# Strassen's seven half-size products in five output projections of a two-block model

### What does this kernel compute?

```python
# first block (attention and state-space branches merged): y is 512 x 1024
x = x + gate * (y @ w_out)
# sgu layers 0 and 3: s * silu(z) is L x 2048, w_out 2048 x 1024
def sgu_mixer(h, w_in, gain, w_s, b_s, w_out):
    ...
    s = u * mixed.reshape(bsz, length, SGU_WIDTH)
    return (s * jax.nn.silu(z)) @ w_out
# rwkv layer 1: w_out is 1024 x 1024
    return (out * jax.nn.silu(z)) @ w_out
# mla layer 2: o_l * silu(z_l) is 512 x 2048
            x = x + gate * ((o_l * jax.nn.silu(z_l)) @ mla_w_out[j])
# in sgu layer 0 and rwkv layer 1 the context has the same product
                ctx = ctx + c_gate * sgu_mixer(hc, *sgu_args)
```

### Which lines change?

Five of the six `Residual` stages become `StrassenResidual`. Weights and inputs are split in halves: output features (tile p and tile p + 4), input tiles (first and second half) and tokens. Each pair of output tiles then takes seven products of half the input tiles and half the tokens (256 columns, or 384 where latent and context tokens are taken together) instead of eight. The sums of weight tiles are made on VectorE in SBUF for each pair; the five sums of inputs once per stage, two on VectorE and three on GpSimd. Each product is added to one or two quarters of x with the gate or its negative. The host lays each weight tile beside the one 4 further (`tile_pairs`), so that one transfer brings a pair. The places where the stages are made:

```diff
+def tile_pairs(w):
+
+    t = tiles(w)
+    n, p, words = t.shape
+    return t.reshape(2, n // 2, p, words).transpose(1, 2, 0, 3).reshape(n // 2, p, 2 * words)
...
-        Residual(chip, "w_out1", KD, lambda k: merged[:, k], part(2, 0)),
+        StrassenResidual(chip, "w_out1", merged, [(x_lat, part(2, 0), TL)], A_WORK, A_HL),
...
+    parts = [(chip.view(A_XL, KD, TL), gate[0], TL), (chip.view(A_XC, KD, TC), gate[1], TC)]
...
-            Residual(chip, f"w_sgu_out{layer}", KG, lambda k: s[:, k, 0:TL], gate[0], *ctx)]
+            StrassenResidual(chip, f"w_sgu_out{layer}", s, parts[:2 if nt == 6 else 1], SGU_V + KG * T, A_HL)]
...
-            Residual(chip, "w_mla_out", MH, lambda k: o[:, k], modulated(chip, layer, 2)[0])]
+            StrassenResidual(chip, "w_mla_out", o, [(chip.view(A_XL, KD, TL), modulated(chip, layer, 2)[0], TL)], MLAW, A_HL)]
...
-            Residual(chip, "w_rwkv_out", KD, lambda k: y[:, k, TC:T], gate[0], lambda k: y[:, k, 0:TC], gate[1])]
+            StrassenResidual(chip, "w_rwkv_out", y, [(chip.view(A_XC, KD, TC), gate[1], TC), (chip.view(A_XL, KD, TL), gate[0], TL)],
+                             A_WORK, A_WORK + 5 * KD // 2 * T // 2)]
```

The new stage:

```diff
+class StrassenResidual(Stage):
+    ORDER = (2, 5, 4, 3, 1, 6, 7)
+    A_SUMS = {2: ((1, 0), (1, 1), ALU.add), 5: ((0, 0), (0, 1), ALU.add), 1: ((0, 0), (1, 1), ALU.add),
+              6: ((1, 0), (0, 0), ALU.subtract), 7: ((0, 1), (1, 1), ALU.subtract)}
+    A_ORDER = (2, 5, 1, 6, 7)
+    A_PLAIN = {3: (0, 0), 4: (1, 1)}
+    B_SUMS = {4: ((1, 0), (0, 0), ALU.subtract), 3: ((0, 1), (1, 1), ALU.subtract), 1: ((0, 0), (1, 1), ALU.add),
+              6: ((0, 0), (0, 1), ALU.add), 7: ((1, 0), (1, 1), ALU.add)}
+    B_DVE, B_POOL = (4, 3), (1, 6, 7)
+    B_PLAIN = {2: (0, 0), 5: (1, 1)}
+    RESULTS = {1: ((0, 0, 1), (1, 1, 1)), 2: ((1, 0, 1), (1, 1, -1)), 3: ((0, 1, 1), (1, 1, 1)), 4: ((0, 0, 1), (1, 0, 1)),
+               5: ((0, 0, -1), (0, 1, 1)), 6: ((1, 1, 1),), 7: ((0, 0, 1),)}
+
+    def __init__(self, chip, name, y, parts, b_at, a_at):
+
+        super().__init__(chip)
+        self.kt = y.shape[1]
+        self.half = self.kt // 2
+        self.w = Weights(chip, name, KD // 2, 2 * self.kt * P)
+        self.y, self.t = y, y.shape[2] // 2
+        self.b_sums = {n: chip.view(b_at + i * self.half * self.t, self.half, self.t) for i, n in enumerate(self.B_SUMS)}
+        self.a_sums = {n: chip.view(a_at + i * self.half * P, self.half, P) for i, n in enumerate(self.A_SUMS)}
+        assert b_at + 5 * self.half * self.t <= A_END and (a_at + 5 * self.half * P <= A_W or a_at >= A_WORK)
+        self.pieces = [[], []]
+        self.negated = []
+        at = 0
+        for i, (x, gate, n) in enumerate(parts):
+            minus = chip.view(A_SMALL + 8 * i, KD)
+            self.negated.append((minus, gate))
+            first = 0
+            while first < n:
+                j = (at + first) // self.t
+                width = min(n - first, self.t * (j + 1) - at - first)
+                self.pieces[j].append((x[:, :, first:first + width], {1: gate, -1: minus}, slice(at + first - self.t * j, at + first - self.t * j + width)))
+                first += width
+            at += n
+        self.a_ready, self.b_ready, self.b_pool, self.summed, self.added = (
+            chip.sem(name + "_" + n) for n in "a_ready b_ready b_pool summed added".split())
+
+    def b(self, k, j):
+        return self.y[:, self.half * k:self.half * k + self.half, self.t * j:self.t * j + self.t]
+
+    def a(self, p, i, k):
+        return self.w.view(p % 2, 4, self.half * P)[:, 2 * i + k].rearrange("p (k m) -> p k m", m=P)
+
+    def sync(self, sp):
+        self.w.load(sp)
+
+    def gpsimd(self, pool):
+        for n in self.B_POOL:
+            first, second, op = self.B_SUMS[n]
+            self.nc.gpsimd.tensor_tensor(self.b_sums[n], self.b(*first), self.b(*second), op).then_inc(self.b_pool, 1)
+
+    def tensor(self, pe):
+        for p in range(KD // 2):
+            self.w.landed(pe, p // 2, p % 2)
+            for i, n in enumerate(self.ORDER):
+                if n in self.A_SUMS:
+                    pe.wait_ge(self.a_ready, 5 * p + self.A_ORDER.index(n) + 1)
+                    w = self.a_sums[n]
+                else:
+                    w = self.a(p, *self.A_PLAIN[n])
+                if n in self.B_PLAIN:
+                    x = self.b(*self.B_PLAIN[n])
+                else:
+                    x = self.b_sums[n]
+                    if p == 0 and n in self.B_DVE:
+                        pe.wait_ge(self.b_ready, self.B_DVE.index(n) + 1)
+                    if p == 0 and n in self.B_POOL:
+                        pe.wait_ge(self.b_pool, self.B_POOL.index(n) + 1)
+                if p > 0:
+                    pe.wait_ge(self.added, 7 * (p - 1) + i + 1)
+                products(self.nc, self.chip.bank(i, self.t), [(w[:, k], x[:, k]) for k in range(self.half)]).then_inc(self.summed, 1)
+            pe.drain().then_inc(self.w.used(p % 2), 1)
+
+    def vector(self, dve):
+        v = self.nc.vector
+
+        def a_sum(p, n):
+            first, second, op = self.A_SUMS[n]
+            self.w.landed(dve, p // 2, p % 2)
+            v.tensor_tensor(self.a_sums[n], self.a(p, *first), self.a(p, *second), op).then_inc(self.a_ready, 1)
+
+        def b_sum(n):
+            first, second, op = self.B_SUMS[n]
+            v.tensor_tensor(self.b_sums[n], self.b(*first), self.b(*second), op).then_inc(self.b_ready, 1)
+
+        def add(p, i, n):
+            dve.drain()
+            dve.wait_ge(self.summed, 7 * p + i + 1)
+            for half, j, sign in self.RESULTS[n]:
+                m = p + KD // 2 * half
+                for x, gates, cols in self.pieces[j]:
+                    last = v.scalar_tensor_tensor(x[:, m], self.chip.bank(i)[:, cols], gates[sign][:, m:m + 1], x[:, m], ALU.mult, ALU.add)
+            last.then_inc(self.added, 1)
+
+        a_sum(0, 2)
+        a_sum(0, 5)
+        for n in self.B_DVE:
+            b_sum(n)
+        for n in (1, 6, 7):
+            a_sum(0, n)
+        for minus, gate in self.negated:
+            v.tensor_scalar(minus, gate, -1.0, None, ALU.mult)
+        for p in range(KD // 2):
+            for i, n in enumerate(self.ORDER):
+                add(p, i, n)
+                if n in self.A_SUMS and p + 1 < KD // 2:
+                    a_sum(p + 1, n)
+
+
```

More of the change, by code:

```diff
@@ L196, in prepare @@
                                    tiles(w_in[:, G0 + D:G0 + 2 * D]), tiles(g["w_o_att"][0])], 2)
-    a["w_out1"] = tiles(g["w_out"][0])
+    a["w_out1"] = tile_pairs(g["w_out"][0])
     up = tiles(g["w_up"][0])
@@ L225, in prepare2 @@
         a[f"sgu_bs{layer}"] = np.broadcast_to(g["sgu_b_s_2"][j].reshape(1, -1), (P, SGU_G * P))
-        a[f"w_sgu_out{layer}"] = tiles(g["sgu_w_out_2"][j])
+        a[f"w_sgu_out{layer}"] = tile_pairs(g["sgu_w_out_2"][j])
     for n, name in enumerate("rkvz"):
@@ L232, in prepare2 @@
     a["w_lora2"] = np.stack(second, 2).reshape(1, P, -1)
-    a["w_rwkv_out"] = tiles(g["rwkv_w_out_2"][0])
+    a["w_rwkv_out"] = tile_pairs(g["rwkv_w_out_2"][0])
     w = g["mla_w_in_2"][0]
@@ L242, in prepare2 @@
     a["w_mla_head"] = np.concatenate([uq, ukv], 2)
-    a["w_mla_out"] = tiles(g["mla_w_out_2"][0])
+    a["w_mla_out"] = tile_pairs(g["mla_w_out_2"][0])
     return a
@@ L1797, in sgu_layer @@
     gate = modulated(chip, layer, 2)
-    ctx = (lambda k: s[:, k, TL:T], gate[1]) if nt == 6 else (None, None)
+    parts = [(chip.view(A_XL, KD, TL), gate[0], TL), (chip.view(A_XC, KD, TC), gate[1], TC)]
     return [norm2(chip, layer, nt == 6), SguValues(chip, layer, nt), SguMix(chip, layer, j, nt, side),
-            Residual(chip, f"w_sgu_out{layer}", KG, lambda k: s[:, k, 0:TL], gate[0], *ctx)]
+            StrassenResidual(chip, f"w_sgu_out{layer}", s, parts[:2 if nt == 6 else 1], SGU_V + KG * T, A_HL)]
 class Project(Stage):
```

### What does the profiler show before the change?

How to read it: one execution, slowest core, us unless ns; L and a number is a source line. 1 busy time by engine, 2 the same in 40 slices (tenths; PEclk the granted TensorE clock), 3 DMA queues, 4 the chain that set the end, 5 groups by cost and what they waited for, 6 DMA issues and landing times.

```text
span 5768.0 us, 69055 instructions
## 1 busy us (share of the span) xinstructions
PE 5060.4 (88%) x28334; PEld 2813.9 (49%) x28334; DVE 2118.6 (37%) x3520; ACT 1199.8 (21%) x2111; POOL 707.7 (12%) x893
## 2 busy tenths in 40 slices
PE   6977878899899989998799636997789999999999
PEld 3556635544344434655455326996434444343444
DVE  2347644431133022673310584445324445301110
ACT  2113313320011021120100452222113333201120
POOL 0014300000000000110000374552100000000000
PEclk9989988899999999999899767998889999899999
DMA  3311240012122211442022354342110000021122
GB/s 141 102 61 74 76 149 26 19 74 94 44 73 80 74 44 67 152 154 83 30 87 90 145 197 133 100 104 70 48 48 24 18 18 18 11 79 72 67 74 73
DMA packets 158547, 445.79 MB, mean 77 GB/s; under 512 B 73760, under 2 KB 74016, under 8 KB 140576
## 3 DMA queue, kind: packets, MB, share of 16 engines
q1 hardware_dynamic: 136672, 355.44, 18.1%
q0 software_dynamic: 21568, 85.99, 4.2%
HBM read 372.18 MB, written 69.21 MB: 77 GB/s over the span
## 4 chain that ended last, share of the span: by engine, by line
PE 64%; issue 9%; DVE 7%; PEld 5%; POOLq 5%; DMA 4%; ACT 2%; POOL 2%; DVEq 1%; SPq 1%; PEldq 0%; ACTq 0%
PE psum L373 45%; PE psum L2255 6%; PEld psum L373 5%; PE psum L1981 2%; PE psum L1980 2%; POOLq L2305 2%; DMA sbuf<-terms 2%; POOLq L2303 2%; PE psum L635 1%; PE psum L2003 1%; PE psum L2848 1%; PE psum L1261 1%; DVE sbuf L650 1%; DVE sbuf L1078 1%; PE psum L1229 1%
## 5 line engine op out<-in xcount | busy, mean ns | idle before, releaser
L373 PE MATMUL psum<-sbuf 128*128 128x512 f32 (+4 forms) x8640 | 3209.7, 532 | 201.7 <-DVEq L1472 56.1
L373 PEld LDWEIGHTS psum<-sbuf 128*128 128x128 f32 (+1 forms) x8640 | 1568.1, 191 | 1808.3 <-issue 1748.8
L2848 PE MATMUL psum<-sbuf 64*64 64x64 f32 (+1 forms) x10752 | 421.9, 237 | 24.5 <-SPq L2775 15.3
L2848 PEld LDWEIGHTS psum<-sbuf 64*64 64x64 f32 x10752 | 410.6, 138 | 31.1 <-issue 18.1
L2255 PE MATMUL psum<-sbuf 128*128 128x512 f32 (+1 forms) x1088 | 357.3, 489 | 30.6 <-DVE sbuf L2235 29.5
L2255 PEld LDWEIGHTS psum<-sbuf 128*128 128x128 f32 x1088 | 207.2, 191 | 180.7 <-issue 162.6
L1478 DVE SCALAR_TENSOR_TENSOR sbuf<-psum,sbuf 128x512 f32<-128x512 f32 x64 | 42.3, 682 | 654.6 <-PE psum L373 654.6
L1698 POOL TENSOR_TENSOR sbuf<-sbuf 128x768 f32<-128x768 f32 (+1 forms) x32 | 42.6, 1335 | 1536.5 <-DVEq L1760 1329.4
L585 DVE CUSTOM_DVE_ANT_0 sbuf<-sbuf 128x1024 f32<-128x1024 f32 x160 | 212.2, 1326 | 37.0 <-DMA sbuf<-w_side 21.2
L2493 PE MATMUL psum<-sbuf 64*128 64x512 f32 (+2 forms) x192 | 83.2, 682 | 144.6 <-ACT sbuf L2567 71.1
L2947 ACT ACTIVATE sbuf<-psum 128x256 f32<-128x256 f32 (+3 forms) x384 | 128.5, 368 | 377.4 <-PE psum L2848 259.2
(11 more groups left out here) (277 smaller groups left out, 4790.0 us busy)
## 6 DMA issues: line engine op xcount, KB each, us to landing
sbuf<-w_side POOLq DMA_DIRECT2D x128, 512.0 KB, 3.8
sbuf<-w_sgu_uz SPq DMA_DIRECT2D x32, 1088.0 KB, 5.1
sbuf<-terms SPq DMA_DIRECT2D x115, 256.0 KB, 2.7
sbuf<-w_up SPq DMA_DIRECT2D x22, 1024.0 KB, 4.8
sbuf<-w_merge SPq DMA_DIRECT2D x8, 2560.0 KB, 9.2
sbuf<-w_sgu_v SPq DMA_DIRECT2D x8, 2048.0 KB, 8.0
sbuf<-w_sgu_out SPq DMA_DIRECT2D x16, 1024.0 KB, 4.8
terms<-sbuf SPq DMA_DIRECT2D x8, 1920.0 KB, 11.5
```

The costliest lines, as they stand in the source:

```text
L373: last = nc.tensor.matmul(out, w, x, start=(n == 0), stop=(n == len(pairs) - 1))
L2848: last = t.matmul(out[hs], lhs[hs], rhs[hs], start=start, stop=stop)
```

### How long did it take before?

| | |
|---|---|
| median of 3 executions | 5779.03 us |
| the profiled execution's own time | 5769.78 us |
| its span in the profile | 5768.0 us |
| mean granted TensorE clock | 0.931 |
| TensorE matmuls busy | 5060.4 us, 88%, 28334 instructions |
| TensorE weight loads busy (beside the matmuls) | 2813.9 us, 49% |
| VectorE busy | 2118.6 us, 37%, 3520 instructions |
| ScalarE busy | 1199.8 us, 21% |
| GpSimd busy | 707.7 us, 12% |
| chain of waits that ended last: TensorE | 64% of the span, the matmuls of the helper `products` (L373) 45% |
| VectorE's residual additions (L1478) | 42.3 us busy, 654.6 us idle before them, waiting for L373 |

### What was predicted before the run?

The prediction took TensorE to set the pace in the five stages: 65.4 us of columns go, less 6 (first sums), 5 (drains) and 2 (other waits), plus 1 (last addition), net 53 us, giving 5726 us, range 5708 to 5750.

### Faster or slower?

About level: a run takes 0.36% less time than it did.

The changed kernel takes 5761.97 us (median of 12 runs, 5745.12 to 5767.37); the kernel before took 5782.55 us beside it (12 runs). The ratio is 0.9964, 95% interval 0.9954 to 0.9975: faster by 20.6 us, a third of what leaves TensorE's columns.

The account below looks back on a forecast made before the run.

Parts of the forecast that it names:

- The five stages are bound by TensorE, and one eighth of their columns, 65.4 us, goes.: In the five changed stages, TensorE sets the pace at 522.9 us; seven eighths of the columns remain, saving 65.4 us.
- Narrow matmuls run at the same rate per column.: In TensorE's products, widths 256 and 384 are not held up by weight loads; 0.43 us per 256, half of 0.86.
- TensorE waits for a first sum of weights, 6 us over five stages.: At each stage's start, TensorE waits some 0.9 or 1.5 us for VectorE's first sum of weights, 6 us in all.
- GpSimd's sums are early enough; waiting for a first pair of tiles, or for sums that share ports with GpSimd's, costs 2 us.: At stage starts, GpSimd's 6.5 us sums precede need after some 21 us (widest stage); first tiles or shared ports cost 2 us.
- Twenty drains cost 0.26 us each, 5 us.: TensorE is drained 20 times over the five stages, each showing 0.26 us before the next matmul, 5 us in all.
- The last addition is shorter, 1 us back.: The last addition is shorter than before, which gives 1 us back.
- The way to the other side that the forecast named: VectorE's short additions and sums stall TensorE at every product: 140 at 0.5 us, 70 us, 5796 us; slower given 0.02.

### Why the prediction missed its size

The change replaces eight half-size products by seven in five stages; the sums that this needs are made at each stage's start, those of weights and two of inputs on VectorE and three of inputs on GpSimd. The forecast was 5726 us, 53 us faster, range 5708 to 5750; measured was 5762 us, 20.6 us (0.36%) faster than before. The direction was right, the time lies outside the range, and a gain within 0.5% had been given a chance of 0.09. The main cause is that VectorE and GpSimd blocked one another at the start of each of the five stages, while TensorE waited for VectorE's sums. This cost 31 us: with GpSimd's three sums of inputs moved to VectorE, which adds work to the engine that was waited for, the five stages fell from 577.6 to 546.5 us and the kernel from 5762 to 5727 us. With the sums left on GpSimd and only started after VectorE's two, the stages took 546.4 us and the kernel 5727 us.

Step by step:

- *The five stages are bound by TensorE, and one eighth of their columns, 65.4 us, goes.* Held. Once a stage runs, one output tile takes 18.35 us where it took 20.64, and 12.37 where it took 13.76.
- *Narrow matmuls run at the same rate per column.* Held within 1%: without drains, 112 matmuls of 256 columns take 24.24 us, 0.2164 us each, against 0.215 before. Over the five stages this is 2.0 us.
- *TensorE waits for a first sum of weights, 6 us over five stages.* Held: the idle time before the stages' first matmuls grew from 5.46, 21.70, 15.52, 1.72 and 4.43 to 6.16, 23.00, 16.20, 2.93 and 5.64 us, 5.1 us in all.
- *GpSimd's sums are early enough; waiting for a first pair of tiles, or for sums that share ports with GpSimd's, costs 2 us.* This is the term that failed: the prediction named the shared ports, but gave them no price of their own. GpSimd's 6.5 us per 3072 elements was right. But VectorE's sums were priced as if VectorE were alone. In the widest stage its first four sums took 28.3 us instead of 8.9. The first pairs of output tiles took 42.5 us more than the later ones, against 11.4 us with all sums on VectorE: 31.1 us. Of this, 20.3 us is TensorE idle, waiting for VectorE's sums of inputs after its first products, and 10.8 us is longer matmuls, from longer stretches at the lower clock level. This second part is less certain. In the three kernels whose first pairs wait at most 0.95 us, longer matmuls cost 11.4, 10.3 and 8.8 us there; in the two with long waits, 22.2 us with the drains and 16.3 us without. So the waits brought 5 to 13 us of it.
- *Twenty drains cost 0.26 us each, 5 us.* Under-sized. The 0.26 us is only the visible gap. With the drains taken out, each next pair started 0.50 us sooner after the one before it, and a stage's last pair took 0.08 us less: 7.9 us for the 20.
- *The last addition is shorter, 1 us back.* About right: 1.7 us.

With the measured terms the stages add up: 65.4 - 2.0 - 5.1 - 31.1 - 2.8 - 7.9 + 1.7 = 18.2 us. Here 2.8 is what the first pairs cost even with all sums on VectorE (11.4 us) over what the first tiles cost before (8.6 us); the forecast had no term for it. That the kernel with all sums on VectorE came out at 5727 us, next to the forecast, is in part chance: its drains cost more than was forecast, and its five stages shrank by 49.3 us, not 53.

The way to the other side that the forecast named, VectorE too slow at every product, did not happen: after the first pair TensorE's only gaps were the 0.26 us of the drains.

The Trainium skill, "SBUF — State Buffer", section "Who interferes with whom", has the rule that bears on the failed term: "A DVE instruction with two SBUF inputs contends with a GpSimd instruction that reads SBUF" (DVE is VectorE). The trace agrees: in the widest stage VectorE's sum of 1024 elements was recorded for 7.71 us, where it takes 1.22 alone, and ended 1.1 us after GpSimd's sum. The additions into x read one input from PSUM and one from SBUF; their 384-element form took 615 ns in the changed kernel and 614 ns with GpSimd idle, but they hardly ran beside GpSimd's sums, so nothing here tests them.

### What carries over to other kernels?

Where two engines take turns, as VectorE and GpSimd did here, their operations cost the sum of their times, not the larger. Before work is moved to GpSimd "because it is idle", look at what VectorE does in the same microseconds: if that is on the critical path, do it on VectorE alone, or start GpSimd's part after it. When a change replaces few large operations by many small ones with a set-up ahead of them, price the set-up stage by stage in order of need; here five starts ate more than half of the 65.4 us of columns that went. A drain can cost more than the gap that the profile shows behind it: here 0.50 us, with 0.26 us visible.

### What did the runs show of the hardware?

- VectorE and GpSimd alternated operation by operation: with sums queued on both, a sum of 3072 float32 elements, 3.35 us on VectorE alone, was recorded as 9.82 us beside GpSimd's, and one of GpSimd's as 9.78 us, of which 6.5 us passed after the end of VectorE's. With GpSimd started later, a small VectorE operation within SBUF (128x8, a product with a constant) was recorded as 4.48 us beside GpSimd's last sum; with no sum on GpSimd it took 0.17 us.
- A wait near a stage's start can cost twice, through the clock. The stretches below are of w_sgu_out0, first of the kernel after (after the stretch: its length, busy us and instructions of TensorE's matmuls, its weight loads, VectorE, ScalarE and GpSimd, the granted clock, DMA share and GB/s):

```profile
2656.50:2674.00 17.50, 13.27 (x33) 7.34 (x33) 17.50 (x3) 0.00 (x0) 17.50 (x3) 0.79 0.00 1
2674.00:2683.60 9.60, 7.73 (x17) 4.04 (x17) 9.60 (x2) 0.00 (x0) 6.33 (x1) 0.75 0.00 0
2683.60:2704.80 21.20, 20.96 (x64) 12.02 (x65) 15.32 (x27) 0.00 (x0) 0.00 (x0) 1.00 0.00 0
```

and the same of the kernel with all sums on VectorE:

```profile
2657.50:2675.00 17.50, 17.47 (x47) 10.09 (x48) 17.50 (x9) 0.00 (x0) 0.00 (x0) 0.86 0.00 1
2675.00:2684.60 9.60, 9.60 (x31) 5.59 (x30) 9.34 (x13) 0.00 (x0) 0.00 (x0) 1.00 0.00 0
```

  The granted clock is a mean over a stretch in which TensorE runs at 1.2 or 2.4 GHz. Where TensorE had idled 4.2 us for a sum, the second stretch has 0.75, and 16 matmuls took 7.88 us, 0.49 us each; where it had not idled, the stretch has 1.00, and at 1.00 a pair's 112 matmuls take 36.43 us, 0.33 us each. What sets the length of the low stretches stays open. After the same 2.94 us of idle time before w_mla_out the clock was 0.50 from 5131 to 5136 us in the kernel with all sums on VectorE, and 1.00 throughout the first 21 us of the stage (from 5113.6 us) in the one with GpSimd later.
